# A state scan's coefficients and products held in a PSUM bank, and its inputs in three steps

## The edit

VectorE's scan gets bank 4 of PSUM for itself: copies of the tile's coefficients (cA, cP), the products (t1, t2, tC), and the last states used by the correction (sL). Each of its multiplications and additions then has one operand in SBUF and one in PSUM. The first addition of a local step waits for the first product alone. A correction works on 5 positions at a time in 24 operations a tile, where it worked on 8 or 7 positions in 16. For tiles 2 to 7, the eight input matmuls of a tile come in three steps (2, 3 and 3) on banks 5 to 7, in place of two steps of four on banks 4 to 7. GpSimd's scan stays as it was.

```diff
+        B_SC = 4
...
-        BU_UNITS = {2: 8, 4: 13, 3: 18, 5: 29, 6: 32, 7: 40}
-        BU_AT = {u + c: (ft, c) for ft, u in BU_UNITS.items() for c in range(2)}
+        BU_UNITS = {2: 8, 4: 12, 3: 17, 5: 28, 6: 31, 7: 39}
+        BU_FIRST = tuple([(c, s, B_BU + s) for s in range(SPF)] for c in range(2))
+        BU_STEPS = ([(0, 0, 5), (0, 1, 6)], [(0, 2, 5), (0, 3, 6), (1, 0, 7)], [(1, 1, 5), (1, 2, 6), (1, 3, 7)])
+        BU_AT = {u + x: (ft, x) for ft, u in BU_UNITS.items() for x in range(3)}
...
-            def bu_read_(ft, c):
+            n_br = [0]
+
+            def bu_read_(ft, x):
 
-                for s in range(SPF):
-                    act.wait_ge(bu_done, B_SEQ[ft] * 8 + 4 * c + s + 1)
-                    act.activation(st(ft)[:, :, c, s, :], PS[:, B_BU + s, 0:T].rearrange("p (h j) -> p j h", j=L),
+                for c, s, b in (BU_FIRST if ft < 2 else BU_STEPS)[x]:
+                    n_br[0] += 1
+                    act.wait_ge(bu_done, n_br[0])
+                    act.activation(st(ft)[:, :, c, s, :], PS[:, b, 0:T].rearrange("p (h j) -> p j h", j=L),
                                    ACT.Copy).then_inc(bu_read, 1)
...
-            def bu(ft, c):
+            def bu(ft, x):
 
                 pe.wait_ge(ps_read, ft // 2 + 1)
                 pe.wait_ge(ptr_read, batch[0])
-                for s in range(SPF):
-                    ge(pe, bu_read, n_bu[0] - 3)
-                    if s == SPF - 1:
+                ge(pe, bu_read, n_bu[0])
+                for c, s, b in (BU_FIRST if ft < 2 else BU_STEPS)[x]:
+                    if b == 7:
                         ge(pe, y_read, n_y[0])
-                    pe.matmul(PS[:, B_BU + s, 0:T], BT[32 * s:32 * s + 32, ft, c, :],
+                    pe.matmul(PS[:, b, 0:T], BT[32 * s:32 * s + 32, ft, c, :],
...
+            SC = PS[:, B_SC, :]
+            t1_, t2_ = SC[:, 0:n_loc], SC[:, n_loc:2 * n_loc]
+            cA = SC[:, 2 * n_loc:2 * n_loc + 4 * SPF].rearrange("p (a c s) -> p a c s", a=2, c=2)
+            cP = SC[:, 2 * n_loc + 4 * SPF:2 * n_loc + 4 * SPF * (1 + LVL)].rearrange("p (a c s) -> p a c s", a=2 * LVL, c=2)
+            H = NPC - 1
+            JP = 5
+            sL = SC[:, 0:2 * SPF * H].rearrange("p (c s h) -> p c s h", c=2, s=SPF)
+            tC = SC[:, 2 * SPF * H:2 * SPF * H + JP * SPF * H].rearrange("p (j s h) -> p j s h", j=JP, s=SPF)
+
+            def scan_step(prev, a1, a2, cur, apart):
+
+                n = prev.shape[-1]
+                t1, t2 = [w[:, 0:2 * SPF * n].rearrange("p (c s h) -> p c s h", c=2, s=SPF) for w in (t1_, t2_)]
+                a1, a2 = [x.unsqueeze(3).to_broadcast([P, 2, SPF, n]) for x in (a1, a2)]
+                TT(t1, prev, a1, ALU.mult).then_inc(d_cc, 1)
+                TT(t2, prev[:, ::-1], a2, ALU.mult).then_inc(d_cc, 1)
+                cc.n += 2
+                dve.wait_ge(d_cc, cc.n - 1 if apart else cc.n)
+                cc(TT(cur, cur, t1, ALU.add))
+                cc(TT(cur, cur, t2, ALU.add))
+
+            def scan_correct(ft, j0, c):
+
+                ar, ai = [pw[:, x, j0:j0 + JP, ft * SPF:(ft + 1) * SPF].unsqueeze(3).to_broadcast([P, JP, SPF, H])
+                          for x in range(2)]
+                u, v = [sL[:, x].unsqueeze(1).to_broadcast([P, JP, SPF, H]) for x in (c, 1 - c)]
+                cur = st(ft)[:, j0:j0 + JP, c, :, 1:NPC]
+                cc(TT(tC, u, ar, ALU.mult))
+                cc(TT(cur, cur, tC, ALU.add))
+                cc(TT(tC, v, ai, ALU.mult))
+                cc(TT(cur, cur, tC, ALU.add if c else ALU.subtract))
+
             def state_part(ft, x):
...
                     dve.wait_ge(bu_read, (B_SEQ[ft] + 1) * 8)
+                    cc(dve.tensor_copy(cA[:, 0], A1[:, :, f]))
+                    cc(dve.tensor_copy(cA[:, 1], A2[:, :, f]))
+                    cc(dve.tensor_copy(cP, AP_[:, :, :, f]))
                 if x < nl:
                     for j in range(4 * x, 4 * x + 4):
                         c0 = NPC if j == 0 else 0
-                        step(cc, dve, cw, init[:, :, f, :] if j == 0 else st(ft)[:, j - 1, :, :, :],
-                             A1[:, :, f], A2[:, :, f], st(ft)[:, j, :, :, c0:])
+                        scan_step(init[:, :, f, :] if j == 0 else st(ft)[:, j - 1, :, :, :], cA[:, 0], cA[:, 1],
+                                  st(ft)[:, j, :, :, c0:], True)
                 elif x == nl:
                     for lv in range(LVL):
-                        step(cc, dve, cw, st(ft)[:, L - 1, :, :, 0:NPC - (1 << lv)], AP_[:, 2 * lv, :, f],
-                             AP_[:, 2 * lv + 1, :, f], st(ft)[:, L - 1, :, :, 1 << lv:NPC])
+                        scan_step(st(ft)[:, L - 1, :, :, 0:NPC - (1 << lv)], cP[:, 2 * lv], cP[:, 2 * lv + 1],
+                                  st(ft)[:, L - 1, :, :, 1 << lv:NPC], False)
+                elif x == nl + 1:
+                    cc(dve.tensor_copy(sL, st(ft)[:, L - 1, :, :, 0:H]))
+                    for j0, c in ((0, 0), (0, 1), (JP, 0)):
+                        scan_correct(ft, j0, c)
                 else:
-                    correct(cc, dve, cw, ft, x - nl - 1)
-                if x == nl + 2:
+                    for j0, c in ((JP, 1), (2 * JP, 0), (2 * JP, 1)):
+                        scan_correct(ft, j0, c)
                     dve.tensor_copy(fin[:, :, :, f], st(ft)[:, L - 1, :, :, NPC - 1:NCH].rearrange("p c s b -> p c b s")) \
                         .then_inc(cor_dve, 1)
```

More of the change, by code:

```diff
@@ L419, in build @@
         assert n_xs + 2 * NH2 < Y_UNITS[0] and Y_UNITS[-1] + 3 < n_gl
-        assert not set(Y_AT) & set(BU_AT) and Y_UNITS[2] < n_xb
+        assert len(BU_AT) == 3 * len(BU_UNITS) and Y_UNITS[2] < n_xb
         XT = [(L, meta, 0)]
@@ L1298, in _ @@
             cc = Own(dve, d_cc)
+            SC = PS[:, B_SC, :]
[6 more added lines that the diff above has]
+            tC = SC[:, 2 * SPF * H:2 * SPF * H + JP * SPF * H].rearrange("p (j s h) -> p j s h", j=JP, s=SPF)
+            assert 2 * n_loc + 4 * SPF * (1 + LVL) <= 512 and (2 + JP) * SPF * H <= 512 and (L - 1) % JP == 0
+            def scan_step(prev, a1, a2, cur, apart):
[17 more added lines that the diff above has]
+                cc(TT(cur, cur, tC, ALU.add if c else ALU.subtract))
             def state_part(ft, x):
```

## What the kernel has to compute

```python
p = u @ w_in          # [xb | xc | xv | xs | ga | gb]
...
def _scan_combine(e1, e2):
    a1r, a1i, b1r, b1i = e1
    a2r, a2i, b2r, b2i = e2
    ar = a2r * a1r - a2i * a1i
    ai = a2r * a1i + a2i * a1r
    br = a2r * b1r - a2i * b1i + b2r
    bi = a2r * b1i + a2i * b1r + b2i
    return ar, ai, br, bi

def s5_scan(u, s0_re, s0_im, ab_re, ab_im, bb_re, bb_im):
    bu_re = jnp.einsum('gph,blgh->blgp', bb_re, u)
    bu_im = jnp.einsum('gph,blgh->blgp', bb_im, u)
    ...
    _, _, s_re, s_im = lax.associative_scan(_scan_combine, (a_re, a_im, bu_re, bu_im), axis=1)
    return s_re, s_im
```

## The kernel as it stood

| | before |
|---|---|
| median of 3 runs | 1675.97 us (1675.05 to 1678.27) |
| the profiled execution: its own time | 1674.7 us |
| its span | 1673.0 us |
| TensorE (PE) busy | 1499.4 us, 90% |
| VectorE (DVE) busy | 1003.0 us, 60% |
| ScalarE (ACT) busy | 680.5 us, 41% |
| GpSimd (POOL) busy | 421.2 us, 25% |
| DMA, mean rate | 205 GB/s |

### One profiled run, no edit

The page is one execution under the profiler, slowest core; times in us unless marked ns, Lnnn a source line. Parts: engine busy times, 40 slices in busy tenths (PEclk is TensorE's granted clock), DMA queues, the critical chain, the costliest instruction groups (busy, mean ns, idle before and its releaser), DMA issues.

```text
span 1673.0 us, 20227 instructions
## 1 busy us (share of the span) xinstructions
PE 1499.4 (90%) x7374; PEld 1182.7 (71%) x7374; DVE 1003.0 (60%) x1183; ACT 680.5 (41%) x662; POOL 421.2 (25%) x560
## 2 busy tenths in 40 slices
PE   3999799689889999999999996799998999899993
PEld 3788789688889999999998885554454554454541
DVE  3678965996977834433334434766665665665624
ACT  4322133113223223322233225576666666666641
POOL 1297999900694000000000001111111111111100
PEclk9999899989999999999999998799999999999997
DMA  6323233243233434544444444699999999999955
GB/s 179 76 76 102 76 107 100 71 125 104 76 111 117 124 122 121 205 123 126 125 126 151 145 170 161 238 391 384 384 373 374 370 382 370 364 379 381 371 202 231
DMA packets 167231, 343.50 MB, mean 205 GB/s; under 512 B 25442, under 2 KB 112674, under 8 KB 155256
## 3 DMA queue, kind: packets, MB, share of 16 engines
q1 hardware_dynamic: 154672, 321.80, 55.0%
q0 software_dynamic: 5632, 15.96, 2.6%
q10 hardware_dynamic: 6872, 4.99, 1.0%
HBM read 336.89 MB, written 20.50 MB: 214 GB/s over the span
## 4 chain that ended last, share of the span: by engine, by line
PE 44%; DMA 25%; DVE 23%; ACT 5%; issue 2%; ACTq 0%; POOL 0%; DVEq 0%; SPq 0%; POOLq 0%
PE PS L978 30%; DMA mraw_b<-w_up 23%; PE PS L1093 7%; DVE mLg L1720 4%; DVE spL L1289 4%; ACT mHg L794 3%; DVE st L380 2%; DVE st L381 2%; DVE cw L377 2%; DVE cw L379 2%; PE PS L1201 1%; PE PS L939 1%; PE PS L1181 1%; PE PS L995 1%; ACT spH L598 1%
## 5 line engine op out<-in xcount | busy, mean ns | idle before, releaser
L978 PE MATMUL PS<-uHL,spH 128*128 128x384 f32 (+1 forms) x1984 | 529.5, 349 | 43.0 <-DVE spL L1289 42.0
L978 PEld LDWEIGHTS PS<-uHL,spH 128*128 128x128 f32 x1984 | 370.5, 193 | 59.9 <-issue 45.1
L1289 DVE TENSOR_TENSOR spL<-raw,spH 128x2048 fp32r<-128x2048 f32 x100 | 234.8, 2348 | 282.2 <-ACT spH L598 280.9
L598 ACT ACTIVATE spH<-raw 128x2048 fp32r<-128x2048 f32 x100 | 191.3, 1913 | 430.3 <-PE PS L978 339.2
L978 PE MATMUL PS<-uHL,spL 128*128 128x384 f32 (+1 forms) x992 | 342.9, 346 | 0.0
L1181 PE MATMUL PS<-mHg,xT 128*128 128x512 f32 x512 | 212.0, 414 | 38.0 <-DVE mLg L1720 38.0
L1201 PE MATMUL PS<-mraw_b,aT 128*68 128x512 f32 x512 | 228.3, 599 | 2.0 <-ACT aT L807 2.0
L1720 DVE TENSOR_TENSOR mLg<-mraw_b,mHg 128x2048 fp32r<-128x2048 f32 x64 | 146.3, 2291 | 136.0 <-ACT mHg L794 136.0
L1181 PE MATMUL PS<-mLg,xT 128*64 128x512 f32 x512 | 206.6, 403 | 0.0
L978 PEld LDWEIGHTS PS<-uHL,spL 128*128 128x128 f32 x992 | 192.1, 194 | 0.1
L1720 DVE TENSOR_TENSOR mLg<-mraw_a,mHg 128x2048 fp32r<-128x2048 f32 x64 | 143.9, 2288 | 61.6 <-ACT mHg L794 61.1
(11 more groups left out here) (324 smaller groups left out, 1724.0 us busy)
## 6 DMA issues: line engine op xcount, KB each, us to landing
raw<-w_in SPq DMA_DIRECT2D x64, 1024.0 KB, 5.8
mraw_b<-w_down SPq DMA_DIRECT2D x64, 1024.0 KB, 11.9
mraw_a<-w_gate SPq DMA_DIRECT2D x32, 1024.0 KB, 12.1
mraw_a<-w_up SPq DMA_DIRECT2D x32, 1024.0 KB, 12.6
mraw_b<-w_gate SPq DMA_DIRECT2D x32, 1024.0 KB, 13.2
mraw_b<-w_up SPq DMA_DIRECT2D x32, 1024.0 KB, 13.5
raw<-w_o SPq DMA_DIRECT2D x16, 1024.0 KB, 5.0
raw<-w_conv_out SPq DMA_DIRECT2D x8, 1024.0 KB, 5.4
```

The costliest lines, as they stand in the source:

```text
L598: act.activation(spH[:, s, :], raw[:, s, :], ACT.Copy).then_inc(hi_done, 1)
L978: ins = pe.matmul(PS[:, b + m, 0:rhs.shape[3]], PT[w][:, s, k * UW + m * P:k * UW + (m + 1) * P], rhs[:, a, k0 + k, :], start=first and k ...
L1289: dve.tensor_tensor(spL[:, s, :], raw[:, s, :], spH[:, s, :].bitcast(F32), ALU.subtract).then_inc(lo_done, 1)
```

## Measured

Faster: a run takes 2.6% less time than it did.

The changed kernel takes 1631.05 us, the median of 4 runs (1630.27 to 1634.83); the kernel before takes 1675.51 us in the same comparison (4 runs). The ratio is 0.9739, with a 95% interval from 0.9725 to 0.9752, so 44.5 us came off. The profiled execution has a span of 1632.9 us, against 1673.0 us: these two are 40.1 us apart, and the profiled execution of the changed kernel is the longest of its four (1634.83 us).

The account below looks back on a forecast made before the run. TensorE was taken to be held up waiting for VectorE's spL: 34.3 us from 125 to 385 us plus 8.7 us later, about 43 us. About 35 us back gave 1641 us, range 1629 to 1659.

Parts of the forecast that it names:

- the excess was a wait for GpSimd: VectorE's scan, 125 to 385 us: operations averaging 0.75 to 0.77 us against shortest 357 ns mostly wait inside, presumably for GpSimd.
- one PSUM operand lifts it: VectorE's scan: operations with one PSUM operand are not held up, so each takes 0.36 to 0.42 us.
- a part would fit under a unit: 16 VectorE scan operations plus spL fall from 14.5 to 8.2-9.1 us, under TensorE's 10 us per streamed weight unit.
- The size of the gain: TensorE's waits for spL around the scan: about 35 of 43 us come back; later stages just start earlier.
- The copies and the extra corrections: VectorE: small copies and eight more, shorter corrections per tile add an estimated 6 us in all, mostly in slack.
- The strongest way to the other side: VectorE's scan: PSUM operands stretched like SBUF ones put copies and extra corrections on the path, near 1683 us; slower 0.07.

## Review

### Why the prediction was right, and what it missed

The main cause: GpSimd's scan held up VectorE's scan operations, which read two SBUF operands each, and with one operand in PSUM they run beside it undelayed. Between 125 and 385 us an operation on 200 elements went from about 0.74 us to 0.36 us. VectorE then writes the low half of the next weight unit (spL) in time, and TensorE's waits for it fell from 45.7 to 13.1 us.

- **That the excess was a wait for GpSimd.** The prediction inferred it from a shortest time of 357 ns beside a longest of 1387 ns, and called it presumable. It is shown: with GpSimd's scan left out of the kernel before, the same operations with SBUF operands took 0.36 to 0.37 us and the kernel 1610.1 us.
- **That one PSUM operand lifts it.** The prediction took this from one kind of VectorE addition that already had a PSUM operand and took 569 ns for 400 elements. It is shown by taking the bank away: with the same new code in SBUF the kernel took 1686.0 us, 55 us more than with its operands in the PSUM bank. With only the coefficients back in SBUF it took 1642.3 us, and of the scan's steps only the multiplications were stretched, to 596 and 807 ns.
- **That a part would fit under a unit.** It does: 16 operations at 0.36 us are 5.8 us, with spL at 2.5 us 8.3 us, under the estimated 10 us of a unit, where 14.5 us did not fit.
- **The size of the gain.** The prediction expected 35 of 43 us of waiting back, with no working for the 8 us that were to stay. The 43 us were not quite the wait for spL: 1.0 us of them was for ScalarE, and 3.6 us before another group of products were not counted, so it was 45.7 us. It fell by 32.6 us to 13.1 us, close to the forecast. Two terms were missing. One is a wait of 3.2 us, of the state inputs' products for VectorE's reading of the scan's outputs in their bank, that went as well. The other is TensorE's busy time, about 6 us. What is left of the 44.5 us is not in the traces: the two profiled executions are 40.1 us apart.
- **TensorE's clock, which the prediction left out.** The stage after the mixers starts 41.9 us earlier, the waits give 35.8 us, and about 6 us remain; up to there the same products kept TensorE busy for 708.7 us before and 700.3 us after. The clock can account for it. Before, it was low behind long waits: 0.59 of full speed from 170 to 180 us, where a wait of 6.3 us had ended at 172.2 us, and 0.50 from 330 to 340 us, where a wait of 14.4 us ended at 338.2 us; that is, between its two levels of 1.2 and 2.4 GHz and at the lower one. The mean from 125 to 385 us was 0.92 before and 0.97 after. An estimate from all stretches of 10 us up to there, TensorE's busy time in each times the share of the clock that was missing, is 14 us before and 5 us after. The clock alone was not tested.
- **The copies and the extra corrections.** They were estimated at 6 us of VectorE, mostly in slack. With GpSimd's scan left out of both kernels they come to 8.7 us: the copies take 3.4 us and the corrections 47.3 us where they took 42.0 us. Whether they cost time is open: of these two kernels the changed one took 1616.5 us and the old one 1610.1 us, but its runs spread over 10 us, and the two profiled executions are 0.8 us apart.
- **The strongest way to the other side.** The prediction gave 1683 us, 7 us above the kernel before, if PSUM operands were stretched like SBUF ones. The condition did not hold. The nearest run, the new code with everything in SBUF, took 1686.0 us, which is 12 us above the kernel before in its comparison (1673.9 us): the way was real, and its price was about half of what came.

The Trainium skill states the mechanism, in "SBUF — State Buffer", section "Who interferes with whom": "A DVE instruction with two SBUF inputs contends with a GpSimd instruction that reads SBUF", and one with at most one SBUF input, outside the modes that use two ports, does not. The traces agree on both for the scan's steps: operations with two SBUF inputs lasted up to 1387 ns, those with one at most 372 ns, with GpSimd as busy as before (189.7 and 191.4 us from 125 to 385 us).

One source in SBUF was not enough for every kind of operation. In the changed kernel VectorE's copy of 128 x 144 values within SBUF ran beside GpSimd's correction and took 1261 ns; in the kernel before it came when GpSimd stood still and took 298 ns, and in the changed kernel without GpSimd's scan it took 295 ns. In the same way one operation on a tensor with a factor (TENSOR_SCALAR, 128 x 384) took 1.12 us beside GpSimd, and 0.42 us once GpSimd had finished. Which mode they ran in, no run here shows. The copy in the changed kernel, then in the one before:

```profile
L1578 DVE COPY zl<-zp 128x144 f32<-128x144 f32 x1 | 1.3, 1261 | 0.0
```

```profile
L1532 DVE COPY zl<-zp 128x144 f32<-128x144 f32 x1 | 0.3, 298 | 0.0
```

What is left of the waits, 13.1 us, lies mostly in one wait of 8.7 us around 335 us. There VectorE works on the convolution with SBUF operands while GpSimd corrects a tile. In the order of time of the changed kernel, VectorE, two operations to a row:

```profile
328.52 2.57 DVE L1601 SCALAR_TENSOR_TENSOR tmp<-zp,vecs,tmp 128x384 f32<-128x384 f32 x2
...
332.28 2.55 DVE L1601 SCALAR_TENSOR_TENSOR tmp<-zp,vecs,tmp 128x384 f32<-128x384 f32 x2
...
342.94 1.27 DVE L1601 SCALAR_TENSOR_TENSOR tmp<-zp,vecs,tmp 128x384 f32<-128x384 f32 x2
```

The pair takes 2.6 us while GpSimd works and 1.27 us once it has finished. With GpSimd's scan left out of the changed kernel, TensorE's wait for spL was 2.2 us.

### What to carry to other kernels

Where two engines work on SBUF at once, compare the shortest and the mean time of one shape: here a mean of twice the minimum was a wait inside the instruction, which no list of waits shows. It counts where another engine waits for what that engine writes next. An operand that VectorE reads over and over, even eight coefficients, can be kept in PSUM, and so can an intermediate that VectorE alone writes and reads; here both together were worth 55 us beside the same code in SBUF. Without the other engine's work, the same move gained nothing. Look at the copies too: one with its only source in SBUF was held up here as well.

### What the runs showed of the hardware that was not expected

- The holding up goes both ways. In the changed kernel GpSimd's copy of 128 x 72 values took 5.81 us, from 336.87 to 342.68 us; from 337.18 to 342.52 us VectorE ran three operations with two SBUF sources, one right after another. The copy of the same shape at the same place in the kernel before took 0.32 us. That the one held up the other is read from the order of time; no run tests it alone. After, then before:

```profile
336.87 5.81 POOL L1924 COPY fin<-st 128x72 f32<-128x72 f32 x1
```

```profile
335.17 0.32 POOL L1878 COPY fin<-st 128x72 f32<-128x72 f32 x1
```

- The place of the result did not matter to the scan's steps. With the coefficients in SBUF and the products in PSUM, operations that write to PSUM were stretched (596 and 807 ns) and operations that write to SBUF were not (350 and 362 ns).
